# Cached attention by half sequences with the gated linear attention in its gaps, and one block for out projection, norm and embedding gate, in a two-layer hybrid decoder step

**Trace summary.** One profiled execution on the slowest core, in us unless ns is written; L12 is line 12 of the kernel. 1 busy time (PEld: TensorE's weight loads), 2 busy tenths in 40 slices (PEclk: granted clock), 3 DMA queues, 4 the chain that ended last, 5 costly groups with the idle time before them and its releaser, 6 DMA issues. The chain is left out here.

```text
span 2316.4 us, 38896 instructions
## 1 busy us (share of the span) xinstructions
PE 2051.3 (89%) x16331; PEld 1864.5 (80%) x16331; DVE 961.7 (42%) x1487; ACT 773.5 (33%) x1393; POOL 653.8 (28%) x332
## 2 busy tenths in 40 slices
PE   5998895788879999989989988947978899999897
PEld 4996663677868999989979866536868889999896
DVE  4413535644332333345445054374432143333455
ACT  4433232143241222233354332323422322222434
POOL 0431101510312343334324211043113223343441
PEclk7998885599889999999999987757979999999999
DMA  4221003064112222222043200022702032322221
GB/s 157 92 46 39 7 6 104 1 238 142 54 34 92 74 94 87 72 95 83 28 124 90 50 7 6 19 86 79 271 35 73 29 109 74 101 80 76 83 83 39
DMA packets 169363, 177.10 MB, mean 76 GB/s; under 512 B 47278, under 2 KB 151382, under 8 KB 166964
## 3 DMA queue, kind: packets, MB, share of 16 engines
q1 hardware_dynamic: 164508, 132.58, 18.8%
q0 software_dynamic: 4608, 41.95, 4.9%
q10 hardware_dynamic: 100, 0.46, 0.1%
HBM read 166.11 MB, written 8.86 MB: 76 GB/s over the span
## 5 line engine op out<-in xcount | busy, mean ns | idle before, releaser
L324 POOL TENSOR_TENSOR w_low<-ring,w_high 128x1024 fp32r<-128x1024 f32 x120 | 290.1, 2418 | 620.2 <-ACT w_high L320 620.2
L343 PE MATMUL ps<-x_high,w_high 128*128 128x272 f32 x1664 | 348.3, 291 | 29.1 <-DVE x_low L334 22.3
L320 ACT ACTIVATE w_high<-ring 128x1024 fp32r<-128x1024 f32 x166 | 175.0, 1055 | 517.4 <-PE ps L343 459.0
L343 PE MATMUL ps<-x_high,w_low 128*128 128x272 f32 x1664 | 345.7, 289 | 0.0
L343 PE MATMUL ps<-x_low,w_high 128*128 128x272 f32 x1664 | 345.7, 289 | 0.0
L343 PEld LDWEIGHTS ps<-x_high,w_high 128*128 128x128 f32 x1664 | 263.7, 190 | 30.8 <-DVE x_low L334 23.2
L343 PEld LDWEIGHTS ps<-x_low,w_high 128*128 128x128 f32 x1664 | 264.3, 190 | 0.0
L343 PEld LDWEIGHTS ps<-x_high,w_low 128*128 128x128 f32 x1664 | 263.1, 190 | 0.0
L2635 DVE TENSOR_SCALAR arena<-arena,parb 128x560 f32<-128x560 f32 x44 | 84.5, 1920 | 278.1 <-ACT arena L2583 278.1
L2746 DVE TENSOR_TENSOR hidden_low<-big,hidden_high 128x544 fp32r<-128x544 f32 x88 | 121.4, 1385 | 140.8 <-ACT hidden_high L2692 140.8
L324 POOL TENSOR_TENSOR w_low_in<-ring,w_high 128x1024 fp32r<-128x1024 f32 x46 | 110.2, 2395 | 234.5 <-ACT w_high L320 234.5
(11 more groups left out here) (426 smaller groups left out, 3638.7 us busy)
## 6 DMA issues: line engine op xcount, KB each, us to landing
ring<-in_ffn_w_up SPq DMA_DIRECT2D x44, 1024.0 KB, 5.3
ring<-in_ffn_w_down SPq DMA_DIRECT2D x20, 1024.0 KB, 5.1
ring<-in_w_in SPq DMA_DIRECT2D x18, 1024.0 KB, 5.4
ring<-in_w_out SPq DMA_DIRECT2D x8, 1024.0 KB, 8.9
ring<-in_ple_w_gate SPq DMA_DIRECT2D x8, 1024.0 KB, 4.9
big<-in_state_ssm SPq DMA_DIRECT2D x16, 256.0 KB, 4.1
out_ssm_sample<-big SPq DMA_DIRECT2D x4, 1024.0 KB
arena<-in_x_prompt SPq DMA_DIRECT2D x1, 2048.0 KB
```

Of the source, the lines that this page charges most:

```text
L320: act.activation(wh[:, i % 2], ring[:, n % RING, :, c0:c0 + P], ACT.Copy).then_inc(s_high, 1)
L324: pool.tensor_tensor(low[:, i % 2], ring[:, n % RING, :, c0:c0 + P], wh[:, i % 2].bitcast(F32), ALU.subtract).then_inc(s_low, 1)
L343: last = pe.matmul(ps[:, b + h, 0:HALF], w[:, i % 2, k, :], x[:, k, h * HALF:(h + 1) * HALF], start=(k == 0 and x is x_high and w is wh), ...
```

**Starting point.**

- time of three runs: 2322.96 us median (2322.29 to 2330.13)
- the profiled execution: 2318.17 us, its span 2316.4 us
- PE busy: 2051.3 us, 89% of the span, 16331 matmuls
- DVE, ACT, POOL busy: 961.7 us (42%), 773.5 us (33%), 653.8 us (28%)
- mean granted TensorE clock: 0.896 of full speed
- DMA: 177.10 MB, 76 GB/s over the span

**Reference program.**

```
h = x @ w_in                      # split among SSD (Mamba-2), GLA and MLA heads
m = concat(SSD(h), GLA(h), MLA(h)) @ w_out
x = LN1(alpha * x + m)
x = LN2(alpha * x + ConvGLU(x) + sigmoid(x @ ple_w_gate) * (p[i] @ ple_w_proj))

# GLA, per chunk (4 heads, 32 key and 64 value features), state s:
b   = cumsum(log gate)
o   = (q * exp(b)) @ s + att @ v;   att[i, j] = sum_k q[i,k] k[j,k] exp(b[i,k] - b[j,k]), j <= i
s   = s * exp(b_last) + (k * exp(b_last - b))^T @ v

# MLA for the sampled tokens: 4096 past positions of each of 8 sequences, from a paged cache
s = (q_lat . kv + q_rope . kr) * scale;   p = softmax(s);   o = p @ kv     # kv: 128 features, kr: 32
```

**Change tried.**

- **Half sequences.** A gather fetches 16 rows to a descriptor (`HRUN`), 1 MB of latents and 0.25 MB of rotary keys; there are 16 units u and four slots, three of them in the first three slots of the ring. Four gathers are issued at the start of the block, gather u+3 after `latents(u-1)`. Maximum and exponential are taken over a unit's 512 scores. The merge at the end takes 17 partial results.
- **One block for GLA and past attention.** Pieces of GLA stand at fixed places between the parts of a unit, in the program of every engine (below). ACT keeps all five transposed groups of a unit, DVE only the probabilities; `kvT` is a single buffer, and three PSUM banks take transposes. Instead of the values, POOL spreads the keys over the chunks (128x1024), and the state update is 32 matmuls of 64 columns instead of 4 of 512. `w_out` is loaded after units 12 to 15. The SSD stage's semaphores are cleared by SP. ACT copies two tiles of new keys at the end of the SSD block.
- **One block for out projection, middle norm and embedding gate.** `ple_w_proj` and the embedding rows are loaded to SBUF once the out projection's activations are split; the rows are transposed before the last out product. The products with `ple_w_proj` are done between gate products, four matmuls for each m. The sums of squares go by 32-column weights into four groups of partitions, added by one further matmul. The middle norm writes `x_high` directly (ACT, with the bias), and DVE forms `x_low` from it; the gate products of tiles 0 and 1 begin on each k as it comes. The bias of x itself is added later, tile by tile. The function `layer_norm` is gone.

The core of the diff (the program of each engine in the merged block is written in the same order; `NU` = 16):

```diff
 RUN = 32
+HRUN = RUN // 2
...
-        def new_stage():
+        def new_stage(clearing=None):
             for s in this_stage:
-                nc.gpsimd.sem_clear(s)
+                (clearing or nc.gpsimd).sem_clear(s)
...
+                    def linear_first(u):
+                        j = u // 2 - 1
+                        if u in (2, 4, 6, 8):
+                            tokens(j + 1)
+                        if u in (3, 5, 7, 9, 11):
+                            attention(j)
+                        if u == 13:
+                            new_scores()
+                        if u == 14:
+                            new_probs()
+                        if u == 15:
+                            new_outputs()
+
+                    def linear_second(u):
+                        j = u // 2 - 1
+                        if u == 1:
+                            tokens(0)
+                        if u in (2, 4, 6, 8, 10):
+                            updates(j)
+                        if u in (3, 5, 7, 9, 11):
+                            outputs(j)
+                        if u == 12:
+                            sums_of_squares()
+
+                    gate()
+                    for c in range(5):
+                        across(0, c)
+                    scores(0)
+                    for u in range(1, NU):
+                        for c in range(3):
+                            across(u, c)
+                        across(u - 1, PROBS)
+                        linear_first(u)
+                        across(u, 3)
+                        across(u, 4)
+                        latents(u - 1)
+                        linear_second(u)
+                        scores(u)
+                    across(NU - 1, PROBS)
+                    latents(NU - 1)
```

ACT in that block, and POOL:

```diff
+                    def keep(u, c):
+                        e.wait_ge(s_tr, place[u, c] + 1)
+                        if u:
+                            e.wait_ge(s_sc2, u)
...
+                        if u in (2, 4, 6, 8):
+                            tokens(j + 1)
+                            decays(j + 1)
...
+                    for u in range(1, NU):
+                        for c in range(1, 3):
+                            keep(u, c)
+                        linear_first(u)
+                        keep(u, 3)
+                        keep(u, 4)
+                        kept_output(u - 1)
+                        linear_second(u)
+                        if u + 1 < NU:
+                            keep(u + 1, 0)
+                        exps(u)
...
+                    for u in range(KV):
+                        gather(u)
...
+                    for u in range(1, NU - KV + 1):
+                        e.wait_ge(s_pv2, u)
+                        gather(u + KV - 1)
+                        linear(u)
```

The second merged block, PE:

```diff
+                    for m in range(KD):
+                        if m == KD - 1:
+                            transposed_rows()
+                        e.wait_ge(s_wl, m + 1)
...
+                        split_product(e, m, 2 * (m % 4), wl, mh, ml, s_ml if m == 0 else None)
+                    e.wait_ge(s_sum, KD - 2)
...
+                    last.then_inc(s_mean, 1)
+                    e.wait_ge(s_ptk2, 4)
+                    for m in range(2):
+                        for k in range(2):
+                            layer_product(m, k)
+                    for k in range(KD):
+                        e.wait_ge(s_sq, k + 1)
...
+                    e.wait_ge(s_rstd, 1)
+                    e.wait_ge(s_pk2, 2)
+                    e.wait_ge(s_gwl, 2)
+                    for k in range(KD):
+                        gate_step(0, k)
+                        if k < 4:
+                            layer_product(2 + k // 2, k % 2)
+                        else:
+                            gate_step(1, k - 4)
+                    for k in range(KD - 4, KD):
+                        gate_step(1, k)
+                    for m in range(2, KD):
+                        if m >= 4:
+                            e.wait_ge(s_pm, m - 1)
+                            for k in range(2):
+                                layer_product(m, k)
+                        e.wait_ge(s_gwl, m + 1)
+                        e.wait_ge(s_sg, m - 1)
+                        for k in range(KD):
+                            gate_step(m, k)
```

More of the change, by code:

```diff
@@ L1738, in _, with gate @@
                 def _(e):
[L1739 to L1743 removed]
+                    def gate():
+                        for h in range(2):
+                            last = pe.matmul(ps[:, B_AT + h, 0:HALF], gw, proj[M_G:M_G + 16, J_MISC, h * HALF:(h + 1) * HALF],
+                                             start=True, stop=True)
+                        last.then_inc(s_lg, 1)
@@ new lines, in _ @@
+                    gates()
+                    for c in range(5):
+                        keep(0, c)
+                    decays(0)
+                    keep(1, 0)
+                    exps(0)
+                    for u in range(1, NU):
+                        for c in range(1, 3):
[8 more added lines that the diff above has]
+                        exps(u)
@@ L2388, in build @@
-            layer_norm("ln1", lambda k: col(k, G1), lambda k: col(k, B1), summed=True,
-                       ahead=(split_gate_high, split_gate_low))
-            new_stage()
-            s_pin, s_ptr2, s_ptk2, s_sg, s_pm, s_pa = (
-                sem(f"ple_{n}") for n in ("p_in", "p_tr", "p_tr_kept", "sigmoid", "product", "added"))
-            s_wh, s_wl, s_xh, s_xl = (sem(f"ple_{n}") for n in ("w_high", "w_low", "x_high", "x_low"))
-            pT = big[:, 0:2 * T].rearrange("p (k t) -> p k t", k=2)
```

1218 lines of the change are left out of this document (604 added, 614 removed).

**Predicted.** PE's work and gaps were taken to bound the kernel. Terms of -8.1, -8.9, -13.9, -16.2 and +2.6 gave -44.5 us: 2273.7 from the profiled 2318.17, 2278.5 by the median; 2275 forecast, range 2240 to 2306.

**After the run.** The kernel now needs 1.6% less time.

The first four executions of the changed kernel took 2289.17 us in the median (2279.69 to 2295.08), beside 2324.59 us for the kernel before: a ratio of 0.9839, 95% interval 0.9805 to 0.9873. So the change made the kernel 1.6 to 2.1% faster, 35 to 50 us, where 2275 us was forecast, with 2240 to 2306 as the range. Its executions lie 26 us apart (2269.08 to 2295.08), and where they differ turned out to be one of the things most worth learning here.

What follows compares the result with a forecast made beforehand.

Steps and rivals of the forecast that it cites:

- The attention unit: Merged GLA and attention block: half-sequence units of 6.3 us without GLA, 8.4 even, 15.5 odd; 200.3 us a layer against 208.4.
- units 2 to 9: Merged block, units alternating without and with four-column products: 9.5 + 15.5 + 3 x 23.9 = 96.7 us.
- The merge's own terms: End of the merged block: 14.2 us as before, 4.3 for 8 more products, 1.2 for wider statistics, given as 19.9.
- The plain unit of 6.3 us: Half-sequence attention unit without GLA: 5.55 us of PE work and a 0.66 us wait for ACT's exponential.
- The clock behind the products: Odd units: after each four-column burst some 7 us at 1.2 GHz, costing 2.2 us net beside 4.7 for the products.
- Rival 3: Clock at 1.2 GHz through most of the eleven linear units: about 50 us a layer if all low, chance 0.06.
- Rival 2: Merged attention gives nothing or loses, through PE's 0.66 us wait and ACT's queue: 2291, up to 2310 us, chance 0.28.
- The added costs: Before the first out product, POOL clears 52 semaphores: 1.1 us, and 0.2 for two key copies, +1.3 a layer.
- The second block: Out projection, middle norm and embedding gate in one block: 81.4 us, -13.9 in layer 1 and -16.2 in layer 2.
- two in the 18 above, where PE waits for DVE anyway: Two layer products of 1.85 us each, hidden within the 18 us of the first two gate products.
- The tail: After the last gate product: weight split, sigmoid, product and addition 3.4 us, barrier 0.5.
- the other six products: Remaining six gate products 36.1 us, with four layer products of 7.4 us alongside.

Runs made afterwards that it cites:

- apart: Changed kernel with GLA's pieces all ahead of the attention units instead of between them, on every engine: 2349.29 us, ratio 1.0111 to the kernel before.
- wide_sums: Changed kernel with GLA's four-column products made 64 wide, zero-padded and summed to the same result, plus SP clearing the merged block's semaphores: 2263.33 us, ratio 0.9732.
- one_product: Changed kernel making one 64-column product instead of 16 four-column ones per GLA tile, leaving out work: layer 1 stretch to the out projection 181.8 us, 23.5 less.
- wide_columns: Changed kernel with all 16 four-column GLA products 64 columns wide into one place, computing something else: stretch to the out projection 195.2 and 195.0 us against 205.3.
- half_products: Changed kernel with the first four layer products over one k only, leaving out work: first up product 80.1 and 79.7 us after the last residual, instead of 82.1.

**Why the prediction was right, and where it was off.**

**The attention unit, right, and its sum in part by luck.** Each of the merged block's terms can be set beside its measurement (layer 1, first trace):

| us | worked out | measured |
|---|---|---|
| start to unit 2 | 28 | 27.9 |
| units 2 to 9 | 96.7 | 93.0 (9.4, 13.5, 8.4, 15.1, 8.3, 15.1, 7.5, 15.7) |
| units 10 to 12 | 8.1, 8.2, 7.7 | 7.5, 8.5, 8.7 |
| units 13 to 15 | 11.1, 7.6, 8.1 | 12.2, 7.4, 10.3 |
| last probabilities and merge | 24.8 | 23.1 |
| the block | 200.3 | 198.6 |

Units 2 to 15 come to 147.6 us where 147.5 was worked out, but two errors cancel in it: units 2 to 9 are 3.7 us under their terms, and units 10 to 15 3.8 over. Units 8 and 10 are shorter than worked out, since the small last tile's pieces cost little; unit 3 is 2.0 shorter and unit 15 2.2 longer. (The merge's own terms, 14.2, 4.3 and 1.2, give 19.7, not the 19.9 in the sum.) The plain unit of 6.3 us (5.55 and 0.66 are 6.2, and were written as 6.3) was met by `apart`, with a wait of 0.57 us instead of 0.66. No gather was late: no unit's first transpose waited, and a gather of 1 MB of latents landed in 5.8 us in the median, where one of 2 MB took 12.6. Unit 4 as timeline, where PE waits first for the exponential and then for ACT's copy behind `decays`:

```profile
438.58 1.53 PE L1819 MATMUL ps<-cst,ring 128*128 128x128 f32 x12
...
440.43 1.09 ACT L2003 ACTIVATE xc<-ps 128x512 f32<-128x512 f32 x2
...
440.68 0.63 PE L1819 MATMUL ps<-cst,arena 128*128 128x128 f32 x4 [0.57 <-ACT arena L2009]
...
442.11 1.92 ACT L1964 ACTIVATE arena<-arena 128x2048 f32<-128x2048 f32 x1
...
443.92 0.60 ACT L2003 ACTIVATE xc<-ps 128x512 f32<-128x512 f32 x1
...
445.06 1.06 PE L1828 MATMUL ps<-xc,qls 128*32 128x512 f32 x8 [0.61 <-ACT arena L2003]
```

**The clock behind the products, right in kind and nearly in size.** I let each burst cost 2.2 us net, on top of 4.73 us for the products "when the clock is 2.4 GHz". That reading of the earlier trace rows was wrong. The clock fell within that burst, not only behind it:

```profile
425.68:430.41 4.73, 4.73 (x32) 4.64 (x32) 2.25 (x8) 1.14 (x3) 3.95 (x1) 0.77 0.00 0
```

At full clock the products take 3.63 us, so 1.1 us of the clock's price stood in their own term, and the prediction had 3.3 us for it in all. Measured as an odd unit of the changed kernel (units 3, 5, 7 and 9, both traces and layers, mean 14.7) less one of `wide_sums` (12.0), it is 2.7. Unit 5, and windows of 2 us through it:

```profile
449.03 0.63 PE L1819 MATMUL ps<-cst,arena 128*128 128x128 f32 x4 [0.57 <-ACT arena L2009]
...
449.50 5.17 PE L1764 MATMUL ps<-cst,arena 128*128 128x4 f32 x32
...
454.53 1.95 PE L1819 MATMUL ps<-cst,ring 128*128 128x128 f32 x8
...
459.15 1.09 PE L1788 MATMUL ps<-arena,xc 128*64 128x64 f32 x16
```

```profile
449.00:451.00 2.00, 1.97 (x19) 2.00 (x19) 0.69 (x1) 0.86 (x2) 2.00 (x2) 1.00 0.36 139
451.00:453.00 2.00, 2.00 (x13) 2.00 (x13) 0.00 (x0) 0.00 (x0) 1.71 (x1) 0.57 0.00 0
455.00:457.00 2.00, 2.00 (x19) 1.64 (x22) 2.00 (x4) 1.08 (x2) 0.00 (x0) 0.50 0.00 0
459.00:461.00 2.00, 2.00 (x27) 1.40 (x29) 0.00 (x0) 0.70 (x2) 1.55 (x2) 1.00 0.47 70
```

The clock falls some 2 us into the products here, in the midst of a PE that is busy without a gap, and comes back at the start of the outputs (L1776, 458.23 us). In other units it falls later, up to their end. Units 3, 5 and 7 take 13.5 us or 15.1 in all traces of this order, and nothing between: 13.5 where the products took 3.94 us or less, 15.1 where they took 3.95 or more. `one_product`, `wide_columns` and `wide_sums` show the cause. Rival 3, the clock low through most units, did not come: from unit 3 to 12 no unit without the products has a mean clock under 1.00. Units 1 and 2, behind GLA's chain, unit 13, and in some traces unit 15, are below it. Rival 2, that ACT's copies and the single buffer cost more, is excluded by 14 units of 6.3 us.

**The added costs, right.** From the end of the merge's last copy to the first out product 6.66 us, before 5.60 (589.79 to 595.39); with SP clearing, 1.05 of it went. I had put 1.1 on it. The 0.2 for the two copies of new keys can't be told apart in any run.

```profile
586.20 0.22 ACT L2068 ACTIVATE mixT<-ps 128x64 f32<-128x64 f32 x1 [0.74 <-PE ps L1936]
...
593.08 0.82 PE L333 MATMUL ps<-mix_high,w_high 128*128 128x272 f32 x2 [6.92 <-POOL w_low L314]
```

**The second block, off by 3.5 us a layer.** The step that failed is "two in the 18 above, where PE waits for DVE anyway". The rows are the last residual, the end of 1/std, the first gate product, ACT's weight splits that follow the end of the second and of the last gate product, and the first up product:

```profile
646.57 0.72 DVE L2561 SCALAR_TENSOR_TENSOR xT<-xT,ps 128x544 f32<-128x544 f32 x1 [7.22 <-PE ps L333]
...
659.59 0.66 ACT L2529 ACTIVATE big<-big 128x544 f32<-128x544 f32 x1
...
662.07 0.79 PE L2423 MATMUL ps<-x_high,w_high 128*128 128x272 f32 x2 [4.62 <-ACT x_high L2532]
...
680.27 1.06 ACT L310 ACTIVATE w_high<-ring 128x1024 fp32r<-128x1024 f32 x1
...
724.03 1.06 ACT L310 ACTIVATE w_high<-ring 128x1024 fp32r<-128x1024 f32 x1 [5.67 <-PE ps L2423]
...
728.62 0.79 PE L333 MATMUL ps<-x_high,w_high 128*128 128x272 f32 x2 [4.63 <-PEq L2357]
```

1/std is ready 13.7 us after the residual's start (13.3 after the last product was worked out, 13.8 measured from it). The first two gate products end at 33.7 us after the residual's start, 33.9 after the last product, where 31.3 was worked out: 20.0 us from 1/std on instead of 18. PE is the bound of that piece from its first gate product on, not DVE: it has 12.0 us of gate products and 3.7 of layer products in the 18.2 from 662.07, is busy in all of them, and does the first 4 us at a clock of 0.50:

```profile
662.07:680.27 18.20, 18.20 (x113) 16.90 (x114) 10.26 (x15) 8.61 (x11) 2.40 (x1) 0.88 0.00 1
```

`half_products` shows that these two are paid in full. The tail took 4.6 us instead of 3.9 and the other six products 43.8 instead of 43.5. The out projection with the rows in it took 2.3 and 3.3 us longer than before, 2.65 worked out. In all -11.5 us a layer by the means of two traces, where -13.9 and -16.2 stood; part of the difference is that the first trace of before, from which 97.6 for layer 2 was taken, was 2 us longer there than the second.

**The sum.** -44.5 us was worked out for the changed stretches and 42.0 measured: attention 2.3 us a layer better than its term with its added costs, the second block 3.5 worse. What the working had no term for is the state of the clock in the untouched stages, 13 us from one execution to another. The forecast of 2275 us lies under both medians, 14.2 us under the first (2289.2) and 0.7 under the second (2275.7). The closeness of the second is luck: the two halves' errors of opposite sign cancel in part, and single executions of this kernel lie 26 us apart. That the first median was higher is not shown to have a cause in the kernel.

**What stays open.** Why the clock in the SSD stage stands at 0.5 in one execution and at 1.0 in another, over the same instructions: no experiment varied it alone. That block has products of four columns too, but the traces speak against them: the first of them in layer 1 comes 127.6 us after the block's start before and 132.5 changed, so the 4.9 us between the two arose ahead of them and are the same at the block's end, and over the first of them the clock was 1.00. Open too is what makes the clock fall in unit 13, where the 16 four-column products are not.

**What to carry to other kernels.**

Put a chain-bound stage into the gaps of a PE-bound one piece by piece, and work out each unit by what ends last in it; the sum of such units held to 1% here, though single units were off by up to 2.2 us and the errors cancelled. But look at what the moved matmuls do to TensorE's clock: here a long row of products of four columns, 16 on end, cost its own time and that of the wide matmuls behind it, and making them wider, by zeros that add nothing, won 10 us a layer. To judge a change of 1 or 2%, compare the changed stretches in two traces of each kernel, since the untouched stages moved by 13 us here where the change won 42.

**What the runs showed of the hardware.**

- Sixteen fp32 products with 128x128 weights took 3.68 us with 64 columns each, at a granted clock of 1.00, and 3.63 to 5.17 us with 4 columns each: 3.63 at a clock of 1.00 throughout, more where it fell in them to 0.50. PE was busy without a gap in both. Groups of 16 instructions of 4 columns (0.63 us) between wide matmuls ran at 1.00.
- The clock was 1.00 through units in which PE waited 0.57 us for another engine in each 6.3 us. After a wait of 2.05 us it was at 0.50 within 0.2 to 3.1 us, in one trace ahead of any narrow product; the length of the wait was not varied.
- The same instructions at the same place ran at 0.98 in one execution and at 0.50 in the next, and a stretch with the same code but for two small copies took 181.0 to 195.2 us over the traces and layers of the study (187.4 and 191.2 in layer 1 of two of the kernel before).
- Fifty-two semaphore clears on POOL's queue (3.7 us in all) put 1.05 us on the path of the block that follows.
- A gather of 1 MB in 16-row descriptors landed in 5.8 us, one of 2 MB in 32-row descriptors in 12.6.
